# Where an attention stage starts, spreads its softmax sums, and gets its residual stream back: four edits at the stage's hand-overs

## The chip, the cores and the metric

The program runs on one core of one Trainium2 chip. The metric is the device time of one execution in microseconds (us); lower is better. Five engines work side by side, each through its own instruction list in order: TensorE (PE, matrix products, with its weight loads PEld), VectorE (DVE), ScalarE (ACT), GpSimd (POOL) and SyncE (SP, which here only issues DMAs). They wait for each other through named semaphores. All arithmetic is float32; each large product is split into a high and a low part and done as three matmuls.

## The reference

One step of a two-layer trunk over 128 context tokens and 512 latent tokens of width 1024: a state-space/convolution mixer and a ConvFFN (layer 0), then neighbourhood attention and a ConvFFN (layer 1). The change lies in layer 1's attention, 16 heads of 64:

```
s_loc = einsum('brjqhd,brjkhd->brjhqk', qb, k_loc) * scale + bias      # 256 window keys per 16 queries
s_ctx = einsum('brjqhd,bshd->brjhqs', qb, k_ctx) * scale               # 128 context keys
p = softmax(concatenate([s_loc, s_ctx], axis=-1), axis=-1)
out = p[..., :n_loc] @ v_loc + p[..., n_loc:] @ v_ctx
x = x + g1 * (out @ na_w_out)
```

The context tokens attend to the 128 context keys alone. rmsnorm (1/sqrt of a token's mean square, times a gain) stands ahead of every mixer and ConvFFN.

## The kernel before, in words

**Layout.** Activations lie with the 128 channels of a chunk on the partitions and T = 644 tokens (128 context, 4 of padding, 512 latent) along the free axis; the residual stream `x` is 8 such chunks. A weight tile (`whole_tile`, L623) is 8 chunks of 128x128; per chunk `half_slot` issues six matmuls of 322 columns (L607, L608, L611). Two PSUM tile sets take turns (`tile_free0`, `tile_free1`).

**Before the attention.** V, K and Q are made in this order, 8 tiles each (slots `SLOT_QKV`). For every Q tile m, DVE takes the product out of PSUM (`take`, L1980) and writes `qt` (L2021, L2023). ACT makes the high part of each coming weight tile (`split`, L1088), POOL the low part (`low`, L550). `x` was spilled to DRAM (`x_spill`), and its SBUF space holds the attention's tables: first `bias`, then the staging tile `vs`/`ao`, `sums`, `rsum`, `win`, the values `vtok` and others.

**The attention** runs over 8 pairs of heads i, each in five query blocks b: four of 128 latent queries and one of the 128 context queries; n = 5i + b counts the 40 blocks, h the two heads. Each engine's order is written out by hand:

- PE, step n: `scores(n)` (L1000 window keys, L1004 context keys), `values(n-2)` (L1035), at two steps of five `spread_rows` (L1054), then `turn(n-1)`: transposes of the probabilities (L1015).
- DVE, step n: `scored(n, h)` (L2040) adds the bias to the scores and finds the row maximum, `scaled_out` (L2071, L2073), `turned_copy(n-1)` (L2052); at b = 4 `inverted(i, 0)` and one step later `inverted(i, 1)`: the reciprocals of the sums (L2060); at b = 4 `outputs_low` (L2079, L2081).
- ACT, step n: `probs(n, h)` (exp with row sums, L1387), its share of the copies (L1397), `spread_copy` (L1405), `outputs_high` (L1410, L1412).
- POOL adds windows of the position table and a mask into `bias` (L579), two heads ahead of each i. `scores(n)` waits until `scored(n-1, 0)` has read its bank.

The sums come out with queries on partitions; the outputs have queries along the free axis. So `inverted` writes 1/sum into `rsum` (8 numbers per partition for the four latent blocks, 2 for the context block), and `spread_rows` multiplies a stationary operand that repeats one column 64 times by the identity, once for each block and head. Each of these float32 matmuls stands twice in the trace. `norm_spread` (L657, L660) does the same to the norm's factors, five products at each of five norms.

**After the attention** the output projection runs 8 tiles (slots `SLOT_NA`), and `residual` (L1878) adds each to `x`. `x` comes back from DRAM in one DMA (L518), which SP issues after the last `o_low` and after the outputs `new_k` and `new_v` are stored, in SP's list ahead of the next weight loads. DVE waits for the whole of `x`, clears `acc` (L1613), does four small operations, and then the first `residual`.

Of the kernel before, what the change touches and what calls it, by code (L numbers as in the profile page):

```python
# [55 lines left out]
OWN = 3  # L56
UNITS = 2 * NC
# [72 lines left out]
def trunk(nc, x_prompt, x_sample, state_ssd, cache_k, cache_v, c, c_ctx, ada_w, ada_b, norm_mix_g, norm_ffn_g,  # L130
# [6 lines left out]
    with ExitStack() as ctx:  # L137
# [140 lines left out]
        def na(name, shape, dt=F32):  # L278
# [12 lines left out]
        rsum = na("rsum", [P, 2, NC, 2])  # L291
# [19 lines left out]
            "act_ready x_spilled x_reloaded wdt_loaded wdt_ready dt_summed sc_ready sums_ready group_summed "  # L311
# [42 lines left out]
        def _(sp):  # L354
# [174 lines left out]
        def _(pool):  # L529
# [37 lines left out]
            for s in range(4):  # L567
                low(SLOT_NA, 0, s)
            pool.wait_ge(S["attn_copied"], 1)
            for i in range(C):  # L570
                for hh in range(2):
                    pool.wait_ge(S[f"win_loaded{hh}"], 128 * i + 128)
                    if i > 0:
                        pool.wait_ge(S["scores_taken"], 2 * (NC * (i - 1) + LC - 1) + hh + 1)
                    for t in range(3):
                        dst = bias[:, hh, t, 0:256].rearrange("p (k r c) -> p k r c", k=2, r=ROWS)
                        w = win[:, hh, :, TSTART[t]:TSTART[t] + SPAN].rearrange("p r (k c) -> p k r c", k=2)
                        m = masks[:, t, :].rearrange("p (k c) -> p k c", k=2).unsqueeze(2).broadcast_to([P, 2, ROWS, QW])
                        last = g.tensor_tensor(dst, w, m, ALU.add)  # L579
                    last.then_inc(S["bias_ready"], 1)  # L580
            with pool.Fori(0, NA_SLOTS // 4) as i:
                for s in range(4):
                    low(SLOT_NA + 4, i, s)
# [9 lines left out]
        def _(pe):  # L593
# [59 lines left out]
            def norm_spread(n):  # L653

                bank = 2 if n == 0 else 6
                pe.wait_ge(S["token_inverse"], n + 1)
                t.matmul(ps[:, bank + 1, 0:P], rinv_t[:, LC, 0:1].broadcast_to([P, P]), ident[:], start=True, stop=True  # L657
                         ).then_inc(S["rinv_spread"], 1)
# [307 lines left out]
            for part, i in ((1, 0), (1, 1), (2, 0), (2, 1)):  # L966
                for s in range(4):
                    whole_tile(SLOT_QKV + part * C, i, s, TILE_QKV + part * C, 4, s)
                    if (part, i, s) == (1, 0, 0):
                        v_windows(1, 3)  # L970
                    if (part, i, s) == (1, 0, 1):
                        pe.wait_ge(S["caches_loaded"], 32)
                        pe.wait_ge(S["v_taken"], 2 + C)
                        for n in range(C):
                            mm = t.transpose(ps[:, 4 + n // 4, (n % 4) * P:(n % 4) * P + P], kc[:, n * P:n * P + P], ident[:])
                        mm.then_inc(S["kc_transposed"], 1)
                    if (part, i, s) == (2, 0, 1):
                        pe.wait_ge(S["keys_ready"], C)
                        for n in range(C):
                            mm = t.transpose(ps[:, 6 + n // 4, (n % 4) * P:(n % 4) * P + P], kt[:, n * TQ + NLAT:n * TQ + TQ], ident[:])  # L980
                        mm.then_inc(S["keys_turned"], 1)


            def scores(n):
# [20 lines left out]
                mm.then_inc(S["scores_ready"], 1)  # L1005

# [31 lines left out]
            def spread_rows(i, ctx):  # L1038
# [12 lines left out]
                for b in blocks:  # L1051
                    for h in range(2):
                        out = ps[64 * h:64 * h + 64, 7 if ctx else 6, P if ctx else b * P:2 * P if ctx else b * P + P]
                        mm = t.matmul(out, rsum[:, i % 2, b, h:h + 1].broadcast_to([P, 64]), ident[:], start=True, stop=True)  # L1054
                mm.then_inc(S["sums_spread"], 1)

            for n in range(BLOCKS + 3):
                if n < BLOCKS:
# [20 lines left out]
        def _(act):  # L1079
# [301 lines left out]
            only_splits(SLOT_QKV + C, 4)  # L1381

            def probs(n, h):
# [4 lines left out]
                  accum_out=sums[:, 2 * n + h:2 * n + h + 1]).then_inc(S["probs_ready"], 1)  # L1388

# [35 lines left out]
            act.dma_start(new_v[0, 0].rearrange("s h d -> s (h d)"), vtok[:, 7, :]).then_inc(S["k_stored"], 16)  # L1425
            act.wait_ge(S["keys_out"], 1)
            act.dma_start(new_k[0, 0].rearrange("s h d -> s (h d)"), kc[:]).then_inc(S["k_stored"], 16)
            act.wait_ge(S["k_stored"], 32)

# [29 lines left out]
        def _(dve):  # L1459
# [555 lines left out]
            for m in range(C):  # L2015
# [12 lines left out]

            def scored(n, h):
# [5 lines left out]
                if n >= 2:  # L2035
# [5 lines left out]
                                       ALU.add, ALU.min, nmax[:, n % 2, h:h + 1]).then_inc(S["scores_taken"], 1)  # L2041

# [99 lines left out]
```

## Time and profile before

| | us |
|---|---|
| median of 3 runs (1974.63 to 1974.94) | 1974.92 |
| the profiled execution, its own time | 1977.16 |
| its span, first to last instruction | 1975.4 |
| mean granted TensorE clock | 0.985 |

The profile is of one execution, so durations and positions come from it, and a difference worked out from them is carried over to the median. Its own time is 2.2 us above the median and 1.8 us above its span. Positions in the timeline are us from the span's start: the attention's blocks stand from 1307 to 1420, the output projection follows. The page gives the shares of the engines over all stages, and those hide a stage of 113 us among 1975; for the change, the timeline of that stage is to be read.

### The profile page before, as it was taken

Reading aid. Unit: us, or ns where it says so; the run is one execution under the profiler, and the core shown is the slowest. Engines: PE = TensorE matmul, PEld = TensorE weight load, DVE = VectorE, ACT = ScalarE, POOL = GpSimd, SP = SyncE. Lnnn points to the kernel's source line nnn. Section 1 sums busy time; section 2 is a strip of 40 time slices with the busy share of each in tenths; the row PEclk is TensorE's granted clock in tenths of the full one; section 3 lists DMA queues with packets and bytes.
Section 4 is the critical chain, followed back from the end, with each engine's and each line's share of the span. In section 5 each row is a group of like instructions: output and inputs, shape, how many; then the busy total and the mean of one; then the engine's idle time right before and its main releaser. Section 6 shows DMA issues by size and latency. Waiting matters only on the chain.

```text
span 1975.4 us, 35433 instructions
## 1 busy us (share of the span) xinstructions
PE 1906.4 (97%) x13585; PEld 1822.9 (92%) x13585; DVE 1011.7 (51%) x1899; ACT 672.3 (34%) x1021; POOL 631.0 (32%) x309
## 2 busy tenths in 40 slices
PE   5998999999999999999999999989999999999997
PEld 3997888888899999999999999977799999999997
DVE  5646666677632655403554253557556553135543
ACT  4443222323423344312333321137534343223332
POOL 1222222222132233343334433333132333433342
PEclk8899999999999999999999999989999999999998
DMA  8224444444444122222222432211232222222221
GB/s 322 70 71 154 142 140 140 152 139 159 154 150 126 54 85 64 67 74 84 74 66 60 142 99 79 67 45 32 85 100 58 73 77 60 83 76 74 62 67 73
DMA packets 272885, 192.48 MB, mean 97 GB/s; under 512 B 25371, under 2 KB 259223, under 8 KB 271271
## 3 DMA queue, kind: packets, MB, share of 16 engines
q1 hardware_dynamic: 267638, 182.81, 30.1%
q10 hardware_dynamic: 5168, 8.59, 1.2%
q8 instruction: 55, 0.90, 0.2%
q14 instruction: 24, 0.19, 0.0%
HBM read 181.31 MB, written 10.06 MB: 97 GB/s over the span
## 4 chain that ended last, share of the span: by engine, by line
PE 86%; DVE 6%; ACT 3%; issue 2%; DMA 1%; POOL 0%; SPq 0%; DVEq 0%; ACTq 0%; POOLq 0%
PE ps L607 25%; PE ps L611 25%; PE ps L608 25%; PE ps L679 2%; PE ps L856 1%; PE ps L1035 1%; PE ps L1015 1%; PE ps L1000 1%; DVE mbuf L1779 1%; DVE cs L1786 1%; DVE act_lo L1596 1%; ACT sp L1387 1%; DMA x<-x_spill 1%; PE ps L686 0%; DVE hin L1797 0%
## 5 line engine op out<-in xcount | busy, mean ns | idle before, releaser
L550 POOL TENSOR_TENSOR w_lo<-raw,w_hi 128x1024 fp32r<-128x1024 f32 x244 | 594.7, 2440 | 1254.1 <-ACT w_hi L1088 1254.1
L607 PE MATMUL ps<-act_hi,w_hi 128*128 128x322 f32 x2752 | 846.9, 315 | 7.5 <-DVE x L1878 3.0
L608 PE MATMUL ps<-act_lo,w_hi 128*128 128x322 f32 x2624 | 802.2, 312 | 0.0
L611 PE MATMUL ps<-act_hi,w_lo 128*128 128x322 f32 x2752 | 635.2, 312 | 0.0
L607 PEld LDWEIGHTS ps<-act_hi,w_hi 128*128 128x128 f32 x2752 | 524.7, 191 | 21.8 <-issue 16.2
L608 PEld LDWEIGHTS ps<-act_lo,w_hi 128*128 128x128 f32 x2624 | 497.8, 190 | 0.0
L611 PEld LDWEIGHTS ps<-act_hi,w_lo 128*128 128x128 f32 x2752 | 465.4, 189 | 0.0
L1088 ACT ACTIVATE w_hi<-raw 128x1024 fp32r<-128x1024 f32 x244 | 256.1, 1051 | 371.8 <-PE ps L611 328.1
L607 PE MATMUL ps<-f_hi,w_hi 128*128 128x322 f32 x704 | 214.2, 311 | 0.0
L608 PE MATMUL ps<-f_lo,w_hi 128*128 128x322 f32 x704 | 213.7, 310 | 0.0
L1878 DVE SCALAR_TENSOR_TENSOR x<-ps,mod,x 128x128 f32 (+1 forms) x144 | 54.4, 433 | 265.5 <-PE ps L611 264.9
L611 PE MATMUL ps<-f_hi,w_lo 128*128 128x322 f32 x704 | 161.9, 311 | 0.0
L607 PEld LDWEIGHTS ps<-f_hi,w_hi 128*128 128x128 f32 x704 | 133.5, 190 | 0.0
L608 PEld LDWEIGHTS ps<-f_lo,w_hi 128*128 128x128 f32 x704 | 132.8, 189 | 0.0
L1686 DVE SCALAR_TENSOR_TENSOR ft<-fg,par,ft 128x644 f32<-128x644 f32 x44 | 123.0, 2796 | 6.8 <-DVE ft L1685 6.5
L611 PEld LDWEIGHTS ps<-f_hi,w_lo 128*128 128x128 f32 x704 | 118.0, 188 | 0.0
L1915 DVE TENSOR_TENSOR fg<-ps,spread 128x644 f32<-128x644 f32 x44 | 36.5, 830 | 133.5 <-PE ps L611 121.8
L1347 ACT ACTIVATE fe<-ft,gb 128x130 f32<-128x130 f32 x88 | 44.9, 557 | 127.5 <-DVE ft L1686 127.5
L1343 ACT ACTIVATE ft<-fg,par 128x644 f32<-128x644 f32 x44 | 36.7, 834 | 127.1 <-DVE fg L1915 127.0
L1496 DVE TENSOR_TENSOR acc<-acc,sq 128x644 f32<-128x644 f32 x40 | 58.2, 1456 | 19.8 <-ACT sq L1099 19.8
L1685 DVE SCALAR_TENSOR_TENSOR ft<-fg,par,ft 128x644 f32<-128x644 f32 x44 | 43.3, 984 | 46.3 <-ACT ft L1343 45.8
L1351 ACT ACTIVATE f_hi<-fa 128x644 f32 x44 | 32.7, 743 | 95.0 <-DVE fa L1927 95.0
(293 smaller groups left out, 1951.9 us busy)
## 6 DMA issues: line engine op xcount, KB each, us to landing
ada<-in_ada_w SPq DMA_DIRECT2D x40, 1024.0 KB, 5.6
raw<-in_ssd_w_in SPq DMA_DIRECT2D x44, 512.0 KB, 3.8
raw<-in_ffn_w_gate SPq DMA_DIRECT2D x44, 512.0 KB, 3.7
raw<-in_ffn_w_up SPq DMA_DIRECT2D x44, 512.0 KB, 3.7
raw<-in_ffn_w_down SPq DMA_DIRECT2D x32, 384.0 KB, 3.0
raw<-in_na_w_qkv SPq DMA_DIRECT2D x24, 512.0 KB, 3.7
raw<-in_ffn_w_down SPq DMA_DIRECT2D x32, 320.0 KB, 2.8
first<-in_ada_w SPq DMA_DIRECT2D x8, 1024.0 KB, 13.1
```

The lines of the kernel that those rows point to most:

```text
L550: g.tensor_tensor(w_lo[:, s], raw[:, s % RAW], w_hi[:, s], ALU.subtract).then_inc(S["low_split"], 1)
L607: t.matmul(out, hi, chunk_of(src_hi, k0 + k, cols), start=start, stop=False)
L608: t.matmul(out, hi, chunk_of(src_lo, k0 + k, cols), start=False, stop=False)
L611: mm = t.matmul(ps[:, 2 * tset + h, 0:HALF], lo, chunk_of(src_hi, k0 + k, cols), start=False, stop=stop)
L679: mm = t.matmul(ps[g:g + ADA_COLS, bank, :], csil_w[:, 2 * q + k, :], ada[:, k, b * ADA_N:b * ADA_N + ADA_N], start=(q == 0), stop=(q == A ...
L1088: a(w_hi[:, s], raw[:, s % RAW], ACT.Copy).then_inc(S["high_split"], 1)
L1343: a(ft[k][:], fg[k][:, 1:T + 1], ACT.Copy, scale=w1).then_inc(S["ffn_mid"], 1)
L1347: ins = a(fe[k][:, lo:hi], ft[k][:, lo:hi], ACT.Gelu_apprx_tanh, bias=gb[:, k, stream:stream + 1])
L1496: tt(acc[:], acc[:], sq[:], ALU.add).then_inc(S["squares_used"], 1)
L1685: st.then_wait(stt(dst[:], buf[:, 0:T], w[:, bass.ds(w0, 1)], dst[:], ALU.mult, ALU.add))
L1686: return stt(dst[:], buf[:, 2:T + 2], w[:, bass.ds(w2, 1)], dst[:], ALU.mult, ALU.add)
L1878: ins = stt(dst, ps[:, 2 * k + bank, lo:hi], gate, dst, ALU.mult, ALU.add)
```

## The change

Four edits, and one that copies the third to the norm.

1. **First bias tables and scores inside Q's last tile.** POOL makes the tables of the first two heads ahead of the low parts of the first four projection weights. `scores(0)` is issued between the two halves of Q's last tile, `scored(0, h)` on DVE ahead of that tile's `take`, `probs(0, h)` on ACT ahead of the last weight split.
2. **Sums spread by transposes of a broadcast block.** `inverted` reads each sum 64 times (a broadcast operand) and writes 64 equal reciprocals: `rsum` becomes a 128x128 block for each of the five query blocks, so the reciprocal has 512 and 128 numbers per partition where it had 8 and 2. `spread_rows` then issues one 128x128 transpose per block, for both heads. `rsum` has one buffer where it had two.
3. `norm_spread` uses transposes as well.
4. **`x` reloaded in two parts.** Chunks 0 to 2 (the space of `bias`) as soon as the last scores are taken; chunks 3 to 7 as the whole before. DVE waits for each part where it needs it, after the small operations. `new_v` and `new_k` are stored earlier by ACT, in the time of Q.

```diff
+            sp.wait_ge(S["scores_taken"], 2 * BLOCKS)
+            sp.dma_start(x[:, 0:EARLY * T], x_dram[:, 0:EARLY * T]).then_inc(S["x_early"], 16)
             sp.wait_ge(S["o_low"], C)
             sp.wait_ge(S["k_stored"], 32)
-            sp.dma_start(x[:], x_dram).then_inc(S["x_reloaded"], 16)
+            sp.dma_start(x[:, EARLY * T:C * T], x_dram[:, EARLY * T:C * T]).then_inc(S["x_reloaded"], 16)
...
+            bias_tables(0)
+            for s in range(4):
+                low(SLOT_NA, 0, s)
+            for i in range(1, C):
+                bias_tables(i)
...
-                    mm = t.matmul(ps[:, bank, q * P:q * P + P], rinv_t[:, q, 0:1].broadcast_to([P, P]), ident[:], start=True, stop=True)
+                    mm = t.transpose(ps[:, bank, q * P:q * P + P], rinv_t[:, q, 0:1].broadcast_to([P, P]), ident[:])
...
+                    whole_tile(SLOT_QKV + part * C, i, s, TILE_QKV + part * C, 4, s,
+                               between=(lambda: scores(0)) if (part, i, s) == (2, 1, 3) else None)
...
-                    for h in range(2):
-                        out = ps[64 * h:64 * h + 64, 7 if ctx else 6, P if ctx else b * P:2 * P if ctx else b * P + P]
-                        mm = t.matmul(out, rsum[:, i % 2, b, h:h + 1].broadcast_to([P, 64]), ident[:], start=True, stop=True)
+                    out = ps[:, 7, P:2 * P] if ctx else ps[:, 6, b * P:b * P + P]
+                    mm = t.transpose(out, rsum[:, b, :], ident[:])
...
+            act.wait_ge(S["v_taken"], 2 + C)
+            act.dma_start(new_v[0, 0].rearrange("s h d -> s (h d)"), vtok[:, 7, :]).then_inc(S["k_stored"], 16)
+            only_splits(SLOT_QKV + C, 3)
+            act.wait_ge(S["keys_out"], 1)
+            act.dma_start(new_k[0, 0].rearrange("s h d -> s (h d)"), kc[:]).then_inc(S["k_stored"], 16)
...
+            for s in range(3):
+                split(SLOT_NA, 0, s)
+            probs(0, 0)
+            probs(0, 1)
+            split(SLOT_NA, 0, 3)
...
+                if m == C - 1:
+                    scored(0, 0)
+                    scored(0, 1)
...
-                if i >= 2:
-                    dve.wait_ge(S["sums_spread"], 2 * (i - 2) + ctx + 1)
+                if i >= 1:
+                    dve.wait_ge(S["sums_spread"], 2 * (i - 1) + ctx + 1)
                 u0, u1 = (2 * LC, 2 * NC) if ctx else (0, 2 * LC)
-                v.reciprocal(rsum[:, i % 2].rearrange("p b h -> p (b h)")[:, u0:u1], sums[:, 2 * NC * i + u0:2 * NC * i + u1]
-                             ).then_inc(S["sums_inverted"], 1)
+                v.reciprocal(rsum[:].rearrange("p b (h d) -> p (b h) d", h=2)[:, u0:u1, :],
+                             sums[:, 2 * NC * i + u0:2 * NC * i + u1].unsqueeze(2).broadcast_to([P, u1 - u0, 64])).then_inc(S["sums_inverted"], 1)
...
-            dve.wait_ge(S["x_reloaded"], 32)
             dve.wait_ge(S["k_stored"], 32)
             new_sum()
             deferred_start(4)
+            dve.wait_ge(S["x_early"], 16)
             for m in range(C):
+                if m == EARLY:
+                    dve.wait_ge(S["x_reloaded"], 32)
                 residual(SLOT_NA + m + 1, m % 2, m, MODS + 2, 4 if m < C - 1 else None)
```

The order on DVE at the end of Q, before (the first `vs` rows are the take of Q's last tile, the `ISA sp,nmax` rows are `scored`):

```order
L2021 TENSOR_SCALAR qt<-vs,wb 128x512 [waits tile_free0]
L2023 TENSOR_SCALAR qt<-vs,wb 128x128
L1975 COPY wb<-ps 128x2 [waits slot_used,q_ready]
L1980 TENSOR_TENSOR vs<-ps,spread 128x190
L1980 TENSOR_TENSOR vs<-ps,spread 128x322
L1980 TENSOR_TENSOR vs<-ps,spread 128x128
L2021 TENSOR_SCALAR qt<-vs,wb 128x512 [waits tile_free1]
L2023 TENSOR_SCALAR qt<-vs,wb 128x128
L2040 ISA sp,nmax<-ps,bias 128x384 [waits scores_ready,bias_ready,q_ready]
```

and in the changed kernel:

```order
L2052 TENSOR_SCALAR qt<-vs,wb 128x512 [waits tile_free0]
L2054 TENSOR_SCALAR qt<-vs,wb 128x128
L2040 ISA sp,nmax<-ps,bias 128x384 [waits scores_ready,bias_ready,q_ready]
L2040 ISA nmax 128x1
L2040 ISA sp,nmax<-ps,bias 128x384 [waits bias_ready]
L2040 ISA nmax 128x1
L1989 COPY wb<-ps 128x2 [waits slot_used]
L1994 TENSOR_TENSOR vs<-ps,spread 128x190
```

Block 0's scores now stand ahead of the last tile's take. The order on DVE at the end of the first pair of heads, before:

```order
L2052 COPY ptb<-ps 128x384 [waits o_ready,pt_ready]
L2060 RECIPROCAL rsum<-sums 128x8 [waits probs_ready]
L2040 ISA sp,nmax<-ps,bias 128x384 [waits pt_ready,scores_ready,bias_ready]
L2040 ISA nmax 128x1
L2040 ISA sp,nmax<-ps,bias 128x384 [waits pt_ready,bias_ready]
L2040 ISA nmax 128x1
L2052 COPY ptb<-ps 128x128 [waits o_ready,pt_ready]
L2060 RECIPROCAL rsum<-sums 128x2 [waits probs_ready]
L2040 ISA sp,nmax<-ps,bias 128x384 [waits pt_ready,scores_ready]
```

and in the changed kernel:

```order
L2069 COPY ptb<-ps 128x384 [waits o_ready,pt_ready]
L2077 RECIPROCAL rsum<-sums 128x512 [waits probs_ready]
L2040 ISA sp,nmax<-ps,bias 128x384 [waits pt_ready,scores_ready,bias_ready]
L2040 ISA nmax 128x1
L2040 ISA sp,nmax<-ps,bias 128x384 [waits pt_ready,bias_ready]
L2040 ISA nmax 128x1
L2069 COPY ptb<-ps 128x128 [waits o_ready,pt_ready]
L2077 RECIPROCAL rsum<-sums 128x128 [waits probs_ready]
```

Nothing changes place here; the two reciprocals grow from 8 and 2 numbers to 512 and 128, ahead of the next blocks' `scored`. From the second pair on `outputs_low` stands between the first reciprocal and the next `scored`. On PE the spread of the same sums, before (values of block 3, spread, transposes of block 4, scores):

```order
L1035 MATMUL ps<-ptb,vc 64x128 x2
L1054 MATMUL ps<-ident,rsum 64x128 [waits keys_out,sums_inverted]
L1054 MATMUL ps<-ident,rsum 64x128 x7
L1015 MATMUL ps<-ident,sp 128x128 [waits pt_copied_dve,probs_ready]
L1015 MATMUL ps<-ident,sp 128x128 [waits pt_copied_act,probs_ready]
L1000 MATMUL ps<-kt,qt 128x256 [waits scores_taken]
```

and in the changed kernel:

```order
L1044 MATMUL ps<-ptb,vc 64x128 x2
L1062 MATMUL ps<-ident,rsum 128x128 [waits keys_out,sums_inverted]
L1062 MATMUL ps<-ident,rsum 128x128 x3
L1024 MATMUL ps<-ident,sp 128x128 [waits pt_copied_dve,probs_ready]
L1024 MATMUL ps<-ident,sp 128x128 [waits pt_copied_act,probs_ready]
L990 MATMUL ps<-kt,qt 128x256 [waits scores_taken]
```

Eight products become four transposes, behind the same wait for `sums_inverted`, and the next scores stay behind them.

## Rows read from the trace of the kernel before

**Rows 1.** The page, part 1: busy us (share of the span), instructions
```profile
PE 1906.4 (97%) x13585; PEld 1822.9 (92%) x13585; DVE 1011.7 (51%) x1899; ACT 672.3 (34%) x1021; POOL 631.0 (32%) x309
```

**Rows 2.** Timeline, entry: start us, us, engine, line, instruction, [idle before <-releaser]
```profile
1307.43 0.94 DVE L1980 TENSOR_TENSOR vs<-ps,spread 128x190 f32<-128x190 f32 x3
...
1308.41 2.63 DVE L2021 TENSOR_SCALAR qt<-vs,wb 128x512 f32<-128x512 f32 x1
...
1310.72 4.33 POOL L579 TENSOR_TENSOR bias<-win,masks 128x256 f32<-128x256 f32 x6
...
1313.85 1.23 PE L1000 MATMUL ps<-kt,qt 64*128 64x256 f32 x4 [5.74 <-DVE nmax L2040]
...
1317.27 1.23 PE L1000 MATMUL ps<-kt,qt 64*128 64x256 f32 x4
...
1321.14 0.70 PE L1000 MATMUL ps<-kt,qt 64*128 64x256 f32 x4
```

**Rows 3.** Windows: stretch, length, PE, PEld, DVE, ACT, POOL busy, clock, DMA, GB/s
```profile
1310.00:1312.00 2.00, 0.00 (x0) 0.00 (x0) 1.71 (x2) 0.00 (x0) 2.00 (x3) 0.51 0.00 0
...
1318.00:1320.00 2.00, 2.00 (x20) 1.69 (x16) 1.03 (x4) 0.43 (x1) 0.00 (x0) 0.50 0.20 41
...
1436.00:1438.00 2.00, 0.39 (x3) 0.42 (x4) 1.40 (x5) 1.35 (x2) 0.21 (x1) 1.00 0.20 52
...
1486.00:1488.00 2.00, 0.94 (x7) 0.68 (x5) 0.92 (x5) 1.57 (x4) 0.00 (x0) 1.00 0.01 4
...
1492.00:1494.00 2.00, 2.00 (x9) 2.00 (x9) 0.60 (x2) 0.00 (x0) 0.00 (x0) 0.50 0.51 156
```

**Rows 4.** Windows, one steady pair of heads
```profile
1360.00:1372.87 12.87, 12.25 (x136) 9.68 (x136) 9.16 (x32) 9.19 (x30) 4.18 (x6) 1.00 0.15 29
```

**Rows 5.** Timeline of DVE and PE around the reciprocals of pair 6
```profile
1403.63 0.19 DVE L2060 RECIPROCAL rsum<-sums 128x8 f32<-128x8 f32 x1
1403.74 1.03 DVE L2079 TENSOR_TENSOR act_lo<-vs,act_hi 128x512 fp32r<-128x512 f32 x1
...
1404.90 0.54 DVE L2040 CUSTOM_DVE_ANT_0 sp<-ps,bias 128x384 f32<-128x384 f32 x1
1404.94 1.04 PE L1054 MATMUL ps<-ident,rsum 128*64 128x128 f32 x16
...
1406.28 0.29 DVE L2052 COPY ptb<-ps 128x128 f32<-128x128 f32 x1 [0.35 <-PE ps L1015]
1406.28 0.70 PE L1000 MATMUL ps<-kt,qt 64*128 64x256 f32 x4
1406.48 0.15 DVE L2060 RECIPROCAL rsum<-sums 128x2 f32<-128x2 f32 x1
...
1407.25 0.56 DVE L2040 CUSTOM_DVE_ANT_0 sp<-ps,bias 128x384 f32<-128x384 f32 x1 [0.61 <-PE ps L1004]
```

**Rows 6.** Lines by shape: busy us, mean ns of one
```profile
L2060 DVE RECIPROCAL rsum<-sums 128x8 f32<-128x8 f32 x8 | 1.5, 193 | 0.0
L2060 DVE RECIPROCAL rsum<-sums 128x2 f32<-128x2 f32 x8 | 1.2, 154 | 0.0
...
L2073 DVE TENSOR_TENSOR vs<-ps,spread_sums 128x512 f32<-128x512 f32 x8 | 5.5, 687 | 0.5 <-ACT spread_sums L1405 0.5
```

**Rows 7.** One line's instructions: ns min/median/max, first and last start
```profile
L1542 DVE RECIPROCAL roots<-roots x4: 216/216/217, 517.1 to 1491.8; 128x10 f32<-128x10 f32 x4
```

**Rows 8.** Timeline after the attention: DVE and PE at the reload of x
```profile
1435.00 0.59 DVE L1613 MEMSET acc<- 128x644 f32 x1 [12.38 <-DMA x<-x_spill]
...
1437.62 0.39 PE L607 MATMUL ps<-act_hi,w_hi 128*128 128x322 f32 x1 [2.97 <-DVE x L1878]
```

**Rows 9.** Timeline of PE: a run of transposes, and one norm's spread
```profile
1181.38 1.03 PE L959 MATMUL ps<-ident,vwin 128*128 128x128 f32 x8
...
1495.90 0.38 PE L657 MATMUL ps<-ident,roots 128*128 128x128 f32 x2
...
1496.93 0.40 PE L607 MATMUL ps<-act_hi,w_hi 128*128 128x322 f32 x1
```

More of the change, by code:

```diff
@@ L56 @@
 OWN = 3
+EARLY = 3
 UNITS = 2 * NC
@@ L290, in trunk @@
         nmax = na("nmax", [P, 2, 2])
-        rsum = na("rsum", [P, 2, NC, 2])
+        rsum = na("rsum", [P, NC, P])
         win = na("win", [P, 2, ROWS, 48])
@@ L310, in trunk @@
             "squares_ready squares_used squares_summed roots_ready token_inverse rinv_spread scaled_ready rinv_ready pool_scaled act_high "
-            "act_ready x_spilled x_reloaded wdt_loaded wdt_ready dt_summed sc_ready sums_ready group_summed "
+            "act_ready x_spilled x_early x_reloaded wdt_loaded wdt_ready dt_summed sc_ready sums_ready group_summed "
             "group_ready prep_ready xtok_ready xtok_taken ctok_ready ctok_taken rows_ready rows_exp seg_ready "
@@ L566, in _, with bias_tables @@
             pool.wait_ge(S["x_spilled"], 32)
-            for s in range(4):
-                low(SLOT_NA, 0, s)
             pool.wait_ge(S["attn_copied"], 1)
-            for i in range(C):
+            def bias_tables(i):
                 for hh in range(2):
@@ L656, in norm_spread @@
                 pe.wait_ge(S["token_inverse"], n + 1)
-                t.matmul(ps[:, bank + 1, 0:P], rinv_t[:, LC, 0:1].broadcast_to([P, P]), ident[:], start=True, stop=True
-                         ).then_inc(S["rinv_spread"], 1)
+                t.transpose(ps[:, bank + 1, 0:P], rinv_t[:, LC, 0:1].broadcast_to([P, P]), ident[:]).then_inc(S["rinv_spread"], 1)
                 for q in range(LC):
-                    mm = t.matmul(ps[:, bank, q * P:q * P + P], rinv_t[:, q, 0:1].broadcast_to([P, P]), ident[:], start=True, stop=True)
+                    mm = t.transpose(ps[:, bank, q * P:q * P + P], rinv_t[:, q, 0:1].broadcast_to([P, P]), ident[:])
                 mm.then_inc(S["rinv_spread"], 1)
@@ L965, in _ @@
                 v_windows((3 + s) // 4, (3 + s) % 4)
[L966 to L981, printed above, removed]
             def scores(n):
@@ L1005, in scores @@
                 mm.then_inc(S["scores_ready"], 1)
+            for part, i in ((1, 0), (1, 1), (2, 0), (2, 1)):
+                for s in range(4):
+                    whole_tile(SLOT_QKV + part * C, i, s, TILE_QKV + part * C, 4, s,
+                               between=(lambda: scores(0)) if (part, i, s) == (2, 1, 3) else None)
+                    if (part, i, s) == (1, 0, 0):
+                        v_windows(1, 3)
+                    if (part, i, s) == (1, 0, 1):
+                        pe.wait_ge(S["caches_loaded"], 32)
+                        pe.wait_ge(S["v_taken"], 2 + C)
+                        for n in range(C):
+                            mm = t.transpose(ps[:, 4 + n // 4, (n % 4) * P:(n % 4) * P + P], kc[:, n * P:n * P + P], ident[:])
+                        mm.then_inc(S["kc_transposed"], 1)
+                    if (part, i, s) == (2, 0, 1):
+                        pe.wait_ge(S["keys_ready"], C)
+                        for n in range(C):
+                            mm = t.transpose(ps[:, 6 + n // 4, (n % 4) * P:(n % 4) * P + P], kt[:, n * TQ + NLAT:n * TQ + TQ], ident[:])
+                        mm.then_inc(S["keys_turned"], 1)
             def turn(n):
@@ L1415, in _ @@
                 i, b = n // NC - 1, n % NC
-                if n < BLOCKS:
+                if 0 < n < BLOCKS:
                     probs(n, 0)
@@ L1424, in _ @@
                     outputs_high(i)
[L1425 to L1428, printed above, removed]
             for part in range(2):
@@ L2014, in _, with scored @@
             st.then_wait(v.memset(sums[:], 0.0))
+            def scored(n, h):
+                if n % NC == 0:
+                    dve.wait_ge(S["bias_ready"], 2 * (n // NC) + h + 1)
+                if h == 0:
+                    dve.wait_ge(S["scores_ready"], n + 1)
+                if n >= 2:
+                    dve.wait_ge(S["pt_ready"], 2 * (n - 2) + h + 1)
+                c0 = 0 if n % NC < LC else 256
+                bt = BTYPE[n % NC] if n % NC < LC else 0
+                v.tensor_tensor_reduce(sp_[:, n % 2, h, c0:384], ps[:, (2 * n + h) % 3, c0:384], bias[:, h, bt, c0:384], -1.0, BIG,
+                                       ALU.add, ALU.min, nmax[:, n % 2, h:h + 1]).then_inc(S["scores_taken"], 1)
             for m in range(C):
                 k = m % 2
+                if m == C - 1:
+                    scored(0, 0)
+                    scored(0, 1)
                 dve.wait_ge(S["slot_used"], SLOT_QKV + 2 * C + m + 1)
@@ L2027, in _ @@
                     v.tensor_copy(kc[:].rearrange("p (b n) -> p b n", b=2), ps[:, 6:8, :]).then_inc(S["keys_out"], 1)
-            def scored(n, h):
-                if n % NC == 0:
-                    dve.wait_ge(S["bias_ready"], 2 * (n // NC) + h + 1)
-                if h == 0:
-                    dve.wait_ge(S["scores_ready"], n + 1)
-                if n >= 2:
-                    dve.wait_ge(S["pt_ready"], 2 * (n - 2) + h + 1)
-                c0 = 0 if n % NC < LC else 256
-                bt = BTYPE[n % NC] if n % NC < LC else 0
-                v.tensor_tensor_reduce(sp_[:, n % 2, h, c0:384], ps[:, (2 * n + h) % 3, c0:384], bias[:, h, bt, c0:384], -1.0, BIG,
-                                       ALU.add, ALU.min, nmax[:, n % 2, h:h + 1]).then_inc(S["scores_taken"], 1)
             def turned_copy(n):
@@ L2084, in _ @@
                 i, b = n // NC - 1, n % NC
-                if n < BLOCKS:
+                if 0 < n < BLOCKS:
                     scored(n, 0)
```

3 lines of the change are left out of this document (1 added, 2 removed).

## The prediction, made before the changed kernel ran

> **What bounds the kernel now.** I read the page first: PE is busy 97% of the span, DVE 51% [rows 1]. So work taken from PE counts fully, and DVE looks free. The change lies in 113 of 1975 us, so I read the windows of that stage next. A steady pair of heads takes 12.87 us; PE is busy 12.25 of them, DVE 9.16, ACT 9.19, POOL 4.18 [rows 4]. PE bounds here too, but DVE has only 3.7 us of room per pair, and not in one piece. Then the timeline at the three hand-overs: entry, sums, exit.
>
> At the entry PE stands 5.74 us until DVE has taken block 0's scores [rows 2]: Q's last tile is first multiplied out on DVE (2.63 us beside POOL's subtraction), and POOL's tables begin only at 1310.72. During this wait the granted clock falls to half and stays there until about 1320; blocks started at 1313.85 and 1317.27 take 3.42 and 3.87 us, where a steady one takes 12.87 / 5 = 2.57 [rows 2 to 4]. At the exit PE stands 2.97 us until the first residual is added, and DVE 12.38 us for `x` [rows 8]. The sums cost PE 1.04 us of products per pair [rows 5], and DVE almost nothing: 193 and 154 ns [rows 6].
>
> **The change part by part.**
>
> *Reciprocals.* Per pair DVE now makes reciprocals of 512 and 128 numbers per partition instead of 8 and 2. No row has one of that size. Rows for 2, 8 and 10 numbers take 154, 193 and 216 ns [rows 6, 7]: (216 - 154) / 8 = 7.75 ns per further number. An ordinary DVE operation adds (687 - 290) / 384 = 1.03 ns per number [rows 5, 6]. So the reciprocal is the expensive kind. With 7.75 ns: 154 + 510 x 7.75 = 4.11 us and 154 + 126 x 7.75 = 1.13 us. Bounds: 0.69 us, were it to stream like the 512-wide product of rows 6; 3.5 us with the flattest slope, (193 - 154) / 6 = 6.5; 6.0 us with the steepest, (216 - 193) / 2 = 11.5. I take 4.11, from the widest spread of sizes.
>
> The Trainium skill, page "VectorE: DVE Perf Modes", section "Walkthrough: the 8-slice pipeline in each mode", says that a reciprocal is an iterative divide with a repeat count of 8, where a simple operation gives one result per cycle. By that rule an estimate of 8 x 1.03 = 8.2 ns makes the long one 4.4 us and the sum below 2.4 us larger; the small sizes in the trace agree within a tenth, and no run here shows the large one.
>
> Where do these land? In pair 6 the first reciprocal starts at 1403.63 and the next block's `scored` at 1404.90, with no idle time between [rows 5]. The reciprocal grows by 4.11 - 0.19 = 3.92; of this about 0.4 comes back, since the 1.03 us subtraction behind it then no longer runs beside POOL's table additions. So that `scored` starts 3.5 later, at 1408.4, and ends at about 1409.0. Behind it on PE wait the next scores, which started at 1406.28 and now can't before 1409.1: 2.8 lost. PE itself comes to the spread at 1404.94 and now waits for the sums until about 1407.9, a stall of 3.0; that the spread is then 0.4 shorter is lost in the wait for the scores. The second reciprocal adds 0.98, against DVE's idle 0.35 and 0.61 in that stretch [rows 5]: it fills the holes, so DVE stays some 3.5 behind, and the block's values and the second spread hold PE for another 0.5. From there PE has no idle time to give back: 3.4 us per pair. That is 8 x 3.4 = 27 us; the last pair pays too, since the projection's first tile stands in PE's list behind its second spread. By the bounds: 3.5 us gives 8 x 2.8 = 22, 6.0 us gives 8 x 5.3 = 42. At 0.69 us nothing is late: the first reciprocal's added 0.5 fits into the time by which the `scored` of 1404.90 ends (0.54 later) before PE's scores at 1406.28.
>
> *Spread.* 8 transposes take 1.03 us [rows 9], so four take about 0.6 where 16 recorded products took 1.04. It's worth 0.4, with the context block 0.5 us per pair, 4 us in all, but only where PE isn't waiting for the reciprocal. I count nothing here.
>
> *The clock.* What a stall of 3 us does to it, the trace shows both ways. The entry's wait brought the half clock while it lasted; a tile with a gap at 1486 to 1488 was followed by half clock in 1492 to 1494; the 2.97 us at the exit (1434.65 to 1437.62) left it at full [rows 3, 8]. The new stall is as long as that last one, but followed by two smaller waits, and the attention's products fill PE less densely than the projection's. I take a fall in six or seven of the eight pairs, and 1.5 us each, by the rows' 3.42 and 3.87 against 2.57 for a block or two: +10 us. Bounds: 0, and 8 x 2.3 = 18.
>
> *Entry.* `scores(0)` moves into Q's last tile; PE's work up to 1308.11 (= 1313.85 - 5.74) stays the same. `scores(1)` then waits only for the take of the last tile, which ended about 1.3 us after PE's last product (three pieces, 0.94 us [rows 2]): 1309.5 instead of 1313.85. The 2.63 us of `qt` remain on DVE ahead of block 1's `scored`, so scores(2) comes at about 1313 instead of 1317.27 and scores(3) at 1315.6 to 1317, with the clock at full or fallen, instead of 1321.14: a gain of 4 to 5.5; I take 4.5. Bounds: 0, if what gates block 1 is late by as much, and 5.5. POOL's 4.33 us of tables [rows 2] move into Q's tiles, where POOL has one subtraction per tile to do and nothing waits for its next low part for several tiles; DVE's Q work may be slowed beside them as it is beside the subtraction now, but only Q's last tile has PE waiting for it. The exponential's table load goes under Q as well. New waits: ACT's for `keys_out` ahead of the split of the first projection weight, met since block 2 of Q.
>
> *Exit.* Chunks 0 to 2 of `x` are requested after the last scores, so they are there before the projection's first tile ends: the 2.97 us go, 3.0. The rest (5/8) starts after `o_low` without the wait for the stores and is needed three tiles later. Queued behind it on SP are the next two weight tiles, needed four tiles later. Bounds 0 to 3.0.
>
> *Norms.* One norm's ten products take 1496.93 - 1495.90 = 1.03 us; five transposes by rows 9 about 0.55. Five norms, of which the first stands beside a wait for DMA: 4 x 0.5 = 2.0.
>
> Sum: +27 + 10 - 4.5 - 3.0 - 2.0 = +27.5. The profiled execution would go from 1977.2 to about 2005; its own time stands 2.2 above the median, so the median goes from 1974.9 to 2002.
>
> **The rivals.**
>
> *The clock holds.* All as above without falls: 27 - 9.5 = +17.5, 1992. For it: the exit's stall [rows 3, 8]. Against it: two of the three idle stretches.
>
> *The reciprocal streams.* With a broadcast operand, long rows might run at about the 0.69 us of an ordinary 512-wide operation. Then DVE's room takes it, PE keeps the shorter spreads, and the time is faster: -9.5 - 4 = -13.5, 1961. It decides from about 2 us per long reciprocal downward: there the pairs' delay and the gains cancel. For it: small operations are all dominated by fixed time, and the slope rests on 62 ns. Against it: an ordinary operation would have grown by 8 ns from 2 to 10 numbers, not 62 [rows 5 to 7].
>
> *The attention falls into half clock as a whole.* Every pair's stall comes before the clock is back. 40 blocks at 3.65 instead of 2.57 cost 43 us; the reciprocals add between nothing (hidden in the slower PE) and 27. In the middle 43 + 14 - 9.5 = +47, 2022. For it: from 1310 to 1320 the clock stayed low over several us of busy PE [rows 3]. Against it: steady attention, with its six transposes per block, is granted 1.00 [rows 4]. The Trainium skill, page "TensorE: Matmul & The Clock Gate", section "Part 4: PE-mode transpose", says that transposes don't count as PE-busy in the same way for the clock; by that rule, turning products into transposes makes this rival likelier, while rows 4 show that the present share of them does no harm.
>
> **How the numbers follow.** Forecast 0.60 (its own range, from 22 + 4 - 9.5 to 42 + 10 - 9.5 and the like: 1991 to 2018); clock holds 0.18; reciprocal streams 0.12; half clock throughout 0.07; 0.03 for a cancelling middle. A measurement of this kernel tells 0.2% or 4 us from no change. Faster 0.12, same 0.02, slower 0.86. The range takes in the forecast and the holding clock and about half of the fallen one: 1985 to 2020.
>
> **What would show it.** Right: two RECIPROCAL rows of about 4.1 and 1.1 us; PE's spread idle about 3 us per pair, released by DVE's `rsum`; a pair of about 16 to 18 us; half clock in slices of the attention; PE's second scores at about 1309.5; no PE wait on `x` after the attention; norm spreads half as long. Wrong: reciprocals under 2 us, or pairs that stay at 13 us because the next `scored` doesn't stand behind them.

## The result, and the profile after

The changed kernel takes 1997.73 us (median of four runs, 1993.49 to 2000.23), the kernel before 1974.80 us on the same chip: 22.9 us more, a ratio of 1.0112 [1.0097, 1.0127]. It is slower, as forecast (2002.0, range 1985 to 2020). The profiled execution took 1996.92 us, 19.8 more than the profiled one of before; positions below come from it.

The page of the changed kernel, its span and part 1 (busy us, share of the span, instructions):

```profile
span 1995.2 us, 35141 instructions
...
PE 1912.1 (96%) x13440; PEld 1823.7 (91%) x13440; DVE 1041.7 (52%) x1899; ACT 672.8 (34%) x1021; POOL 631.1 (32%) x309
```

Against [rows 1] only DVE has moved much: 30.0 us more. PE has 145 instructions fewer (fewer products in the spreads) and is yet 5.7 us longer busy, which hints at the clock: PE's busy time grows where it runs at half (four window products of `scores` took 1.23 us at half clock and 0.70 at full, [rows 2]).

**The sums.** The changed kernel's lines by shape on DVE in the attention (busy us, mean ns of one, idle before):

```profile
L2077 DVE RECIPROCAL rsum<-sums 128x512 f32<-128x512 f32 x8 | 26.7, 3342 | 0.0
...
L2077 DVE RECIPROCAL rsum<-sums 128x128 f32<-128x128 f32 x8 | 7.5, 943 | 0.0
```

They stand where 193 and 154 ns stood [rows 6]: (26.7 + 7.5) - (1.5 + 1.2) = 31.5 us more, which is DVE's whole increase. PE's waits from 1300 to 1445 (total us, times, longest):

```profile
PE ps L1062 <- DVE rsum L2077: 15.5, 8, 2.0
...
PE ps L990 <- DVE nmax L2040: 3.2, 6, 1.7
PE ps L1044 <- issue: 1.6, 4, 0.6
PE ps L990 <- DVE vs L1994: 1.1, 1, 1.1
```

The first line didn't exist before: PE stands at each of the eight latent spreads for 1.9 to 2.0 us. The timeline of the spread in the third pair shows how it comes about:

```profile
1351.79 3.34 DVE L2077 RECIPROCAL rsum<-sums 128x512 f32<-128x512 f32 x1
...
1355.05 0.63 DVE L2096 TENSOR_TENSOR act_lo<-vs,act_hi 128x512 fp32r<-128x512 f32 x1
...
1355.19 0.66 PE L1062 MATMUL ps<-ident,rsum 128*128 128x128 f32 x4 [1.92 <-DVE rsum L2077]
...
1355.79 0.55 DVE L2040 CUSTOM_DVE_ANT_0 sp<-ps,bias 128x384 f32<-128x384 f32 x1
...
1356.40 0.70 PE L990 MATMUL ps<-kt,qt 64*128 64x256 f32 x4 [0.34 <-DVE nmax L2040]
...
1356.95 0.94 DVE L2077 RECIPROCAL rsum<-sums 128x128 f32<-128x128 f32 x1
...
1357.95 0.44 PE L1044 MATMUL ps<-ptb,vtok 128*64 128x128 f32 x4 [0.62 <-issue]
```

In [rows 5] the spread waited for nothing, and `scored` followed the reciprocal by 1.3 us; now it follows by 4.0, and PE waits three times in a row: for the reciprocal, for the row maximum, and at the next values. The third wait has no releaser in the profile; ACT's copy of that block's probabilities (L1416, 1357.60 to 1357.85) ends just ahead of it. It is not the long reciprocal's: the kernel with a small reciprocal, below, has the same wait of 0.61 us. The subtraction (L2096) shrank from 1.03 to 0.63 us, as forecast.

**The clock.** Windows of the changed kernel, first six of its pairs of heads from `scores` to `scores`, then two stretches of the second of them (stretch, length, PE, PEld, DVE, ACT, POOL busy, clock, DMA, GB/s):

```profile
1320.88:1335.34 14.46, 11.84 (x121) 9.18 (x120) 11.70 (x30) 9.14 (x29) 4.15 (x7) 1.00 0.14 28
1335.34:1351.54 16.20, 13.25 (x121) 10.04 (x120) 12.55 (x32) 9.26 (x29) 4.18 (x7) 0.89 0.13 26
1351.54:1366.74 15.20, 11.91 (x120) 9.21 (x119) 12.44 (x32) 9.13 (x29) 4.16 (x7) 1.00 0.14 27
1366.74:1384.24 17.50, 14.79 (x120) 11.32 (x119) 12.70 (x32) 9.38 (x29) 4.17 (x7) 0.80 0.12 24
1384.24:1401.52 17.28, 14.75 (x120) 11.14 (x119) 12.69 (x32) 9.38 (x29) 4.16 (x7) 0.80 0.12 24
1401.52:1417.13 15.61, 13.32 (x121) 10.10 (x120) 12.60 (x32) 9.14 (x29) 4.17 (x7) 0.89 0.13 27
...
1336.00:1340.00 4.00, 1.94 (x24) 1.34 (x20) 4.00 (x4) 0.00 (x0) 0.19 (x1) 1.00 0.21 41
1340.00:1344.00 4.00, 3.49 (x19) 2.53 (x19) 3.67 (x12) 3.26 (x10) 0.00 (x0) 0.58 0.24 48
```

The pair of 15.20 us kept the full clock (1.00, 2.4 GHz): against 12.87 [rows 4] it shows the reciprocals' own price, 2.33 us. The first pair, of 14.46 us, kept it too; it took 12.88 before (1326.14 to 1339.02), so there the price is 1.6. The others had a stretch at half clock (1.2 GHz) and took 0.4 to 2.3 us more than 15.20. The last two rows show the order: PE is idle for half of 1336 to 1340 at full clock, and then it is busy again at half. Six such falls are in the records, behind the stalls of eight pairs; the last reaches into the output projection. From `scores(5)` to the output projection it takes 119.86 us (1320.88 to 1440.74) where it took 93.97 (1326.14 to 1420.11): +25.9. At most 8 x 2.33 = 18.6 of them are the reciprocals. A kernel whose clock held over the same stretch, below, divides them better: 17.5 for the reciprocals and 8.4 for the clock.

**Entry and exit.** The changed kernel's timeline of the first blocks, DVE and PE:

```profile
1309.04 0.70 PE L990 MATMUL ps<-kt,qt 64*128 64x256 f32 x4 [1.11 <-DVE vs L1994]
1309.42 2.37 DVE L2054 TENSOR_SCALAR qt<-vs,wb 128x128 f32<-128x128 f32 x1
...
1312.45 0.70 PE L990 MATMUL ps<-kt,qt 64*128 64x256 f32 x4 [1.68 <-DVE nmax L2040]
...
1315.87 0.49 PE L990 MATMUL ps<-kt,qt 64*128 64x256 f32 x2
```

These are `scores(1)`, `scores(2)` and `scores(3)`, before at 1313.85, 1317.27 and 1321.14 [rows 2]. PE's waits of 5.74 us are two of 1.11 and 1.68, and `scores(5)` comes 5.26 us earlier; the take of Q's last tile but one stood 0.37 earlier already, so the entry gave 4.9. Q's 2.4 us on DVE are still in the way. At the exit no wait of PE for `x` is left, where it was 2.97 us [rows 8]. The changed kernel's timeline of the first residual, on DVE:

```profile
1444.72 0.18 DVE L1600 TENSOR_TENSOR pads<-mod,pads 128x16 fp32r<-128x16 f32 x1
1449.29 1.14 DVE L1892 SCALAR_TENSOR_TENSOR x<-ps,mod,x 128x128 f32<-128x128 f32 x3 [4.39 <-PE ps L620]
```

DVE now waits for PE's product and not for the transfer. From the start of the projection to its last residual 2.2 us are gained. The norm's spread behind it, on PE:

```profile
1515.90 0.27 PE L666 MATMUL ps<-ident,roots 128*128 128x128 f32 x1
1516.01 0.60 PE L668 MATMUL ps<-ident,roots 128*128 128x128 f32 x4
1516.36 0.39 PE L616 MATMUL ps<-act_hi,w_hi 128*128 128x322 f32 x1
```

Five transposes hold PE for 0.46 us, where ten products took 1.03 [rows 9].

### The profile page after: what moved, and what is told of

Same layout as the page of the kernel before. It is cut to its first block, busy times and chain, and to the rows that moved or that the text cites. A ratio compares the mean times of both kernels' runs of the same rounds, so it can differ in the third digit from the quotient of the medians.

```text
span 1995.2 us, 35141 instructions
## 1 busy us (share of the span) xinstructions
PE 1912.1 (96%) x13440; PEld 1823.7 (91%) x13440; DVE 1041.7 (52%) x1899; ACT 672.8 (34%) x1021; POOL 631.1 (32%) x309
## 4 chain that ended last, share of the span: by engine, by line
PE 88%; DVE 6%; ACT 2%; issue 2%; DMA 1%; SPq 0%; POOL 0%; DVEq 0%; ACTq 0%
PE ps L616 26%; PE ps L620 25%; PE ps L617 25%; PE ps L687 2%; PE ps L864 1%; PE ps L990 1%; PE ps L1024 1%; DVE rsum L2077 1%; PE ps L1044 1%; DVE mbuf L1793 1%; DVE cs L1800 1%; DVE act_lo L1610 1%; ACT sp L1399 1%; PE ps L694 0%; DMA first<-in_ada_w 0%
## 5 line engine op out<-in xcount | busy, mean ns | idle before, releaser
L616 PEld LDWEIGHTS ps<-act_hi,w_hi 128*128 128x128 f32 x2752 | 526.4, 191 | 19.8 <-issue 14.0
```

Of the source, the lines that this page charges most:

```text
L616: t.matmul(out, hi, chunk_of(src_hi, k0 + k, cols), start=start, stop=False)
```

## The experiments

The theory: the slowdown is edit 2 alone. A reciprocal's time grows with every number it writes, PE waits for it in each pair, and the idle time brings the clock down. The rivals: the transposes themselves lower the clock (they take the place of products), or another of the four edits is to blame. Each kernel ran beside the kernel before on the same chip.

**All but the sums.** The changed kernel with edit 2 taken back:

```diff
-        rsum = na("rsum", [P, NC, P])
+        rsum = na("rsum", [P, 2, NC, 2])
...
-                    out = ps[:, 7, P:2 * P] if ctx else ps[:, 6, b * P:b * P + P]
-                    mm = t.transpose(out, rsum[:, b, :], ident[:])
+                    for h in range(2):
+                        out = ps[64 * h:64 * h + 64, 7 if ctx else 6, P if ctx else b * P:2 * P if ctx else b * P + P]
+                        mm = t.matmul(out, rsum[:, i % 2, b, h:h + 1].broadcast_to([P, 64]), ident[:], start=True, stop=True)
...
+                v.reciprocal(rsum[:, i % 2].rearrange("p b h -> p (b h)")[:, u0:u1], sums[:, 2 * NC * i + u0:2 * NC * i + u1]
...
```

> The changed kernel with the sums' part undone (reciprocals of 8 and 2 numbers, products for the spread); entry, exit and norm edits stay. Theory A, the long reciprocal on DVE is the whole loss: PE's wait for rsum is gone, the clock stays at 1.00 through the attention after its first blocks, and the time is the kernel before less entry (4.9), exit (2.2) and norm (2.0), about 1966 (1963 to 1969). Rival B, the loss comes from the new entry or the transposes' lower PE load and the clock: still above 1985.

Measured: 1966.70 against 1976.27 us, 0.9948 [0.9935, 0.9962]: 9.6 us faster than before. The other edits gain together what the forecast gave them (-9.5). Its `scores` stand 12.87 us apart from pair to pair, as before.

**The sums alone.** Edit 2 of the change (`inverted`, `spread_rows`, `rsum`, as in the diff ahead of the prediction), in the kernel before.

> The kernel before with the sums' part alone (reciprocals of 512 and 128 numbers, one transpose per block). Theory A: pairs of 15.2 us plus falls of the clock, slower by about 26 us, 2000 (1995 to 2005). Rival B: under 1980.

Measured: 2002.91 us, 1.0136 [1.0120, 1.0151]: 26.6 us slower. PE's waits from 1300 to 1445 and the clock of the stretch, in this kernel:

```profile
PE ps L1053 <- DVE rsum L2059: 15.5, 8, 2.0
PE ps L1000 <- DVE nmax L2039: 7.3, 6, 5.7
```

and the window:

```profile
1320.00:1440.00 120.00, 98.48 (x863) 75.07 (x863) 90.74 (x219) 66.17 (x208) 27.52 (x40) 0.87 0.11 21
```

The same eight waits stand beside the entry's old one of 5.7 us. So the slowdown is edit 2. The two ratios multiply to 1.0083 where the whole change has 1.0112; the difference is about as wide as the intervals, and I don't explain it.

**Small reciprocal, then a copy.** In the changed kernel: the reciprocal of 8 and 2 numbers into a spare space, and a DVE copy that repeats each 64 times; the spread by transposes stays.

```diff
-                v.reciprocal(rsum[:].rearrange("p b (h d) -> p (b h) d", h=2)[:, u0:u1, :],
-                             sums[:, 2 * NC * i + u0:2 * NC * i + u1].unsqueeze(2).broadcast_to([P, u1 - u0, 64])).then_inc(S["sums_inverted"], 1)
+                small = csil_w[:, 0, u0:u1]
+                st.then_wait(v.reciprocal(small, sums[:, 2 * NC * i + u0:2 * NC * i + u1]))
+                v.tensor_copy(rsum[:].rearrange("p b (h d) -> p (b h) d", h=2)[:, u0:u1, :],
+                              small.unsqueeze(2).broadcast_to([P, u1 - u0, 64])).then_inc(S["sums_inverted"], 1)
```

> The changed kernel, but DVE makes the reciprocals of 8 and 2 numbers and an ordinary DVE copy spreads them to the 512 and 128 wide block; block, transposes and everything else as in the changed kernel. Theory A, the iterative reciprocal's rate is what costs: the copy takes about 0.6 us, fits into DVE's room of about 0.8 us ahead of PE's next scores, and the time is about 1965 (1961 to 1970). Rival C, any 512-wide operation at that place on DVE, or the block's transposes, costs the time: above 1985.

Measured: 1966.06 us, 0.9953 [0.9938, 0.9968], 10.2 us faster than before. Its lines by shape on DVE, and a window of one pair:

```profile
L2079 DVE COPY rsum<-csil_w 128x512 f32<-128x512 f32 x8 | 4.9, 611 | 0.3
...
L2079 DVE COPY rsum<-csil_w 128x128 f32<-128x128 f32 x8 | 1.8, 227 | 0.3
L2078 DVE RECIPROCAL csil_w<-sums 128x8 f32<-128x8 f32 x8 | 1.5, 192 | 0.0
```

and the window:

```profile
1344.59:1357.34 12.75, 11.77 (x120) 9.16 (x120) 9.65 (x34) 9.03 (x29) 4.16 (x7) 1.00 0.17 33
```

The same 512 numbers cost 0.80 us (192 + 611) instead of 3.34, so broadcast reading and writing are cheap; it is the reciprocal that is dear. PE has the same transposes as the changed kernel and the clock stays at 1.00, so the rival "transposes lower the clock" falls. It has the single buffer of `rsum` as well, which therefore isn't the cause either. The Trainium skill ("TensorE: Matmul & The Clock Gate", "Part 4: PE-mode transpose") says that transposes don't count as busy for the clock in the same way; in these pairs, with five transposes each in place of ten products, no fall shows. The spread by transposes itself is worth 0.12 us a pair (12.87 to 12.75), about 1 us in all, too little for these runs to tell. The second `scores` of a pair come 0.44 us earlier (2.46 us after the first instead of 2.90), but then PE waits the 0.61 us at the next values that it didn't wait before.

**PE kept busy in the wait.** The changed kernel with products of no use (256 columns, their result is not read) ahead of each latent spread: they fill the time in which PE waits. First eight, then four.

```diff
+FILL = 8
...
+                if not ctx:
+                    for q in range(FILL):
+                        t.matmul(ps[:, 7, 2 * P:4 * P], ident[:], kt[:, 0:2 * P], start=True, stop=True)
```

> The changed kernel with 8 products of 256 columns on PE ahead of each latent spread's wait, into a part of PSUM that nothing reads; they run in the time in which PE waits for the reciprocals, about 1.9 us. Clock theory, the falls after the stalls cost 7 us of the loss: the granted clock stays at 1.00 in the attention and the time falls to about 1990 (1987 to 1993), and the runs lie closer together. Rival D, the falls cost nothing, as PE would wait for DVE anyway: 1997 to 2000.

Measured: 1992.95 us, 1.0087 [1.0072, 1.0103]. The eight were too many: they take 3.56 us, longer than the wait of 1.92, so a pair takes 15.96 us, longer than the 15.20 of an unfilled one at full clock. The clock did hold, but the run does not separate the terms cleanly. So four:

```diff
-FILL = 8
+FILL = 4
```

> As the first filler kernel, but 4 products instead of 8: the 8 took 3.56 us in a wait of 1.92 and made a pair 15.96 us long, 4 take about 1.8. Clock theory: pairs of 15.2 us without falls, that is 6 us below the first filler kernel and 9 to 10 below the changed kernel, 1987 (1985 to 1990). Rival D, the falls are hidden behind DVE: no faster than the first filler kernel by more than 1 us. Rival E, 4 products are too little to keep the clock: falls remain in the rows.

Measured: 1987.08 against 1977.42 us, 1.0047 [1.0034, 1.0060]. Timeline of PE at one spread, then windows of one pair and of the stretch from `scores(5)` to the output projection, in this kernel:

```profile
1367.59 1.99 PE L1052 MATMUL ps<-kt,ident 128*128 128x256 f32 x8
1369.58 0.66 PE L1066 MATMUL ps<-ident,rsum 128*128 128x128 f32 x4
...
1370.80 0.70 PE L991 MATMUL ps<-kt,qt 64*128 64x256 f32 x4 [0.34 <-DVE nmax L2044]
```

and the windows:

```profile
1350.72:1365.93 15.21, 13.85 (x129) 10.66 (x128) 12.45 (x32) 9.13 (x29) 4.17 (x7) 1.00 0.14 28
...
1321.05:1432.51 111.46, 101.12 (x921) 77.53 (x921) 92.06 (x222) 65.18 (x206) 25.37 (x37) 1.00 0.14 31
```

The spread follows the four without a wait, a pair takes 15.21 us as the one above at full clock did, and the clock is 1.00 in all pairs. With the same reciprocals and more work on PE, the stretch takes 111.46 us instead of 119.86: 8.4 us are what the falls cost there, and 111.46 - 93.97 = 17.5 what the reciprocals cost. Over the whole program the ratio falls from 1.0112 to 1.0047, that is 0.65% or some 13 us in the medians (the two ratios come from different chips, and their intervals are 0.13 to 0.15% wide on each side). So idle PE brought the clock down. The two smaller waits of a pair are still there (0.34 and up to 0.6 us), so the falls hang on the wait that was filled. The chip is not the reason: the sums alone and the eight products ran on one and the same chip, and over their attention the clock was 0.87 and 1.00. What stays in the median, +9.7 us, agrees within its interval (6.7 to 11.9) with the 17.5 less the 9.6 that the other edits gain: 7.9.

**The other edits one by one**, each in the kernel before. Norms:

```diff
...
-                    mm = t.matmul(ps[:, bank, q * P:q * P + P], rinv_t[:, q, 0:1].broadcast_to([P, P]), ident[:], start=True, stop=True)
+                    mm = t.transpose(ps[:, bank, q * P:q * P + P], rinv_t[:, q, 0:1].broadcast_to([P, P]), ident[:])
```

> The kernel before with the norm's spread alone as transposes. Theory: five transposes take 0.55 us instead of 1.03 on PE's path, four or five times, so about 2 us faster, 0.999. Rival: PE's later wait for DVE or ACT takes it back, within 0.5 us of before.

Exit (the load in two parts, the early stores):

```diff
+            sp.wait_ge(S["scores_taken"], 2 * BLOCKS)
+            sp.dma_start(x[:, 0:EARLY * T], x_dram[:, 0:EARLY * T]).then_inc(S["x_early"], 16)
...
-            dve.wait_ge(S["x_reloaded"], 32)
...
+            dve.wait_ge(S["x_early"], 16)
...
```

> The kernel before with the reload of x in two parts and the earlier stores alone. Theory: PE's wait for the first residual (2.97 us) goes and nothing else comes late, about 3 us faster, 0.9985. Rival: part of it comes back, as in the changed kernel, where the projection's tiles came only 2.2 us closer; about 2 us faster.

Entry (first tables and scores in Q's last tile; the early stores come with it):

```diff
+            bias_tables(0)
+            for s in range(4):
+                low(SLOT_NA, 0, s)
...
+                               between=(lambda: scores(0)) if (part, i, s) == (2, 1, 3) else None)
...
+                if m == C - 1:
+                    scored(0, 0)
+                    scored(0, 1)
...
```

> The kernel before with the first tables and scores inside Q's last tile, and the earlier stores. Theory: the attention's sixth block starts 4.9 us earlier, and all of it stays, about 5 us faster, 0.9975. Rival: the gain hangs on where the clock's fall lands, and one more fall after the entry takes 1 to 2 us back: 3 us.

Measured against 1977.42 us: norms 1973.26, 0.9985 [0.9974, 0.9995]; exit 1973.48, 0.9982 [0.9974, 0.9991]; entry 1970.45, 0.9967 [0.9954, 0.9980]. Each gains, about as forecast (2.0, 3.0 and 4.5 us; measured 4.2, 3.9 and 7.0 by the medians, 3.0, 3.6 and 6.5 by the ratios). Together they give more than the 9.6 of the first experiment, but each interval is 3 to 5 us wide, so this shows no interaction.

**A faster version.** In the changed kernel's entry `scores(2)` still waits 1.68 us, since Q's last operation on DVE takes 2.37 us. It ends, at 1311.79, within 0.1 us of a low part of a weight tile that POOL makes beside it (1309.16 to 1311.72). On top of the small reciprocal with copy, POOL begins that low part only when Q is written:

```diff
+                if s == 3:
+                    pool.wait_ge(S["q_ready"], C)
```

Its base, the kernel with the small reciprocal, ran again on the same chip.

> The kernel with small reciprocals and a copy once more, on the same chip as the one above, for the comparison: 0.995 of the kernel before, pairs of 12.75 us.

> The kernel with small reciprocals and a copy, and POOL's low part of the fourth projection weight held back until DVE has written the last Q tile. In the changed kernel's trace that tile's last 128-wide write took 2.37 us beside POOL's subtraction where it takes 0.27 alone, and PE waited 1.68 us for the scores behind it. Theory: the write takes 0.3 us, block 1's scored comes 2 us earlier, PE's wait of 1.68 us goes: 1.7 us below the kernel with the copy. Rival: another wait (the exponentials, or the take) ends at the same place: same within 0.5 us.

Measured: the base 1969.49, 0.9958 [0.9944, 0.9972]; with the wait 1965.12 against 1976.35 us of before, 0.9934 [0.9921, 0.9948]. This is the fastest version seen: 11.2 us faster than before, 4.4 us faster than its base (the intervals just overlap). The timeline of this version's entry, all engines:

```profile
1309.11 0.70 PE L992 MATMUL ps<-kt,qt 64*128 64x256 f32 x4 [1.11 <-DVE vs L1996]
...
1309.49 0.28 DVE L2056 TENSOR_SCALAR qt<-vs,wb 128x128 f32<-128x128 f32 x1
...
1309.85 2.37 POOL L553 TENSOR_TENSOR w_lo<-raw,w_hi 128x1024 fp32r<-128x1024 f32 x1 [6.14 <-DVE qt L2056]
...
1310.81 0.70 PE L992 MATMUL ps<-kt,qt 64*128 64x256 f32 x4
```

`scores(2)` follows `scores(1)` after 1.70 us instead of 3.41 and waits for nothing. So the long `qt` was contention with POOL, and not the operation's own time. The Trainium skill ("GPSIMD Engine Reference", "1. Specifications") says that POOL's interfaces to SBUF are shared with VectorE; this pair of rows agrees, 2.37 against 0.28 us.

The gain of 4.4 us is more than the 1.7 expected. The clock shows where the rest may come from; the same window of the base's second run, then of this version:

```profile
1312.00:1316.00 4.00, 3.57 (x22) 2.86 (x24) 1.20 (x5) 1.99 (x6) 0.00 (x0) 0.59 0.00 0
...
1312.00:1316.00 4.00, 3.38 (x39) 2.74 (x40) 2.18 (x8) 2.38 (x9) 0.31 (x2) 1.00 0.00 0
```

From `scores(1)` to `scores(5)` the base took 13.41 us (1307.21 to 1320.62) with a fall to half clock, 11.84 (1307.55 to 1319.39) in its first run, on another chip, without one, and this version takes 10.13 (1309.11 to 1319.24). So 1.7 us are the wait and 1.6 the fall, in these executions; whether the wait's absence keeps the clock up in every execution isn't shown.

## Why the prediction was right, step by step

- **Reciprocals: right in kind, mis-sized.** "With 7.75 ns: 154 + 510 x 7.75 = 4.11 us" measured 3.34, and 1.13 measured 0.94. Between the two sizes the slope is (3342 - 943) / 384 = 6.25 ns per number, and the 3.5 us of the flattest slope of small sizes was the nearer bound. I had taken the slope with the 10-number operation of another line [rows 7]; the two sizes of one line, 8 and 2 [rows 6], gave the better one. That the reciprocal is the dear kind is right: a copy of the same size takes 611 ns. The estimate of 8.2 ns that the prediction worked out from the Trainium skill's repeat count ("VectorE: DVE Perf Modes", "Walkthrough: the 8-slice pipeline in each mode") is a third above the measured 6.25.
- **PE's stall: right place, mis-sized.** Forecast 3.0 us at the spread and 3.4 per pair; measured 1.92 and 2.33. The forecast's own working has pair and reciprocal grow one for one, so a reciprocal of 3.34 gives 3.4 - 0.77 = 2.6. Of the last 0.3, some 0.2 is idle time that PE did have to give back, against "From there PE has no idle time to give back": the block behind the second spread takes 2.50 us (1359.23 to 1361.73) where a steady pair of before took 2.72 (1382.78 to 1385.50), and a wait of 0.18 us ahead of its values is gone (rows below, before and in the changed kernel). So 17.5 us and not 27; even the lower bound of 22 was too high.

```profile
1383.89 0.66 PE L1035 MATMUL ps<-ptb,vtok 128*64 128x128 f32 x8 [0.18 <-issue]
...
1360.12 0.66 PE L1044 MATMUL ps<-ptb,vtok 128*64 128x128 f32 x8
```

- **The clock: right.** Falls in six of eight pairs (forecast six or seven), 8.4 us in the profiled attention and some 13 us in the medians, both by the four filling products, against +10 (0 to 18). The reason given, idle PE, is shown by the filled wait. How the falls of the other runs lay, without a profile, stays open.
- **Entry: right.** Gain 4.9 us in the profile (forecast 4.5): `scores(1)` at 1309.04 (1309.5), `scores(2)` at 1312.45 (about 1313), `scores(3)` at 1315.87 (1315.6 to 1317). The clock stayed at full there in the changed kernel, and from `scores(1)` to `scores(5)` it took 11.84 us. In the profiles of four other runs with the same entry (all but the sums, both with filling products, the second run with small reciprocals) it fell to half, and the stretch took 13.4 to 14.5 us. So the 4.9 holds for an execution without a fall; what decides between the two is open. The 2.4 us of `qt` behind it I had foreseen as slowed beside POOL, but had not asked what moving POOL's work would give: that is the faster version.
- **Exit: right, smaller in the profile.** The wait for `x` is gone, but 2.2 us instead of 3.0 came, since the projection now begins at half clock after the last pair's stall. Alone, without that stall, 3.6.
- **Norms: right.** 0.46 us for 1.03. In the profiled run the last one's gain is hidden by a longer stretch at half clock ahead of it, 1508 to 1514 (0.50 throughout).
- **The rivals.** The clock does not hold: with the wait filled it does, at 1987, and the forecast for it was 1992. A streaming reciprocal would have given 1961; the kernel with the copy, whose reciprocal and copy take 0.80 us instead, gives 1966. Some 3 us of the difference are the spread, put at 0.5 us a pair and worth 0.12. Half clock throughout did not come: the mean over the eight pairs is 0.88:

```profile
1320.00:1441.00 121.00, 98.33 (x866) 74.81 (x864) 93.39 (x222) 66.15 (x207) 26.71 (x39) 0.88 0.13 29
```

The median came out 4.3 us below the forecast, and a part of that nearness is luck. Profile against profile, the change costs 19.8 us where 27.5 was forecast: the reciprocals were put 9.5 too high and the clock 1.6, and against that the program outside the attention and the projection takes 1.4 us more, where the norms were to give 2.0. The medians lie 22.9 us apart, 3 us nearer to the forecast, because the profiled execution of before was 2.4 us above its median and that of the changed kernel 0.8 below.

## What to carry to other kernels

Repeat a result after the dear operation, not before: the reciprocal of 8 numbers and a copy to 512 took 0.80 us where the reciprocal of 512 took 3.34. An engine that is busy for half the time can still bound a stage when its longer operation stands ahead of what another engine waits for; look for room in front of that wait, not in the sum. And a wait on PE costs more than its length if the clock falls behind it: here the reciprocals' price of 2.2 us per pair (17.5 / 8) brought about 1.0 (8.4 / 8, in the profile) to 1.6 (13 / 8, in the medians) more.

## What the hardware showed that I had not expected

Idle stretches of PE of 1.9 us per pair, each with two small ones behind it, were enough to bring the clock down in six of eight pairs, while 2.0 us of products without use in their place kept it at 1.00 in all of them and made the kernel 0.65% faster than with PE idle. A DVE operation of 128 numbers per partition took 2.37 us beside one on POOL and 0.28 without it.
